# Modulation pieces moved forward in a mixer's weight stream, modulation sums in column tiles, load and first norm in one block

**Profile.** How to read it: one execution, slowest core, us unless ns; L and a number is a source line. 1 busy time by engine, 2 the same in 40 slices (tenths; PEclk the granted TensorE clock), 3 DMA queues, 4 the chain that set the end, 5 groups by cost and what they waited for, 6 DMA issues and landing times. The chain is left out here.

```text
span 2574.7 us, 33036 instructions
## 1 busy us (share of the span) xinstructions
PE 2231.8 (87%) x13846; PEld 1496.7 (58%) x13847; DVE 730.0 (28%) x1350; ACT 440.9 (17%) x925; POOL 0.2 (0%) x4
## 2 busy tenths in 40 slices
PE   3966899979987998989988889988978956989997
PEld 2755788867875443444423244324447845678886
DVE  3555222344632120011212120112123247422112
ACT  1222100012322111111121211121121122211001
POOL 0000000000000000000000000000000000000000
PEclk9988999989997999999999999999988959579998
DMA  7434466644531976869899999799963620013440
GB/s 288 166 123 147 162 243 240 229 163 161 161 104 68 355 276 216 305 217 352 287 352 397 408 375 348 252 407 374 354 217 131 231 82 1 1 65 114 156 156 17
DMA packets 221679, 559.96 MB, mean 217 GB/s; under 512 B 12752, under 2 KB 111824, under 8 KB 212048
## 3 DMA queue, kind: packets, MB, share of 16 engines
q1 hardware_dynamic: 214528, 547.26, 58.8%
q10 hardware_dynamic: 6992, 10.29, 1.2%
HBM read 556.47 MB, written 1.05 MB: 217 GB/s over the span
## 5 line engine op out<-in xcount | busy, mean ns | idle before, releaser
L1491 PE MATMUL ps<-hT,ring 128*128 128x256 f32 x1408 | 319.1, 386 | 15.5 <-PEq L368 13.7
L1491 PEld LDWEIGHTS ps<-hT,ring 128*128 128x128 f32 x1408 | 272.5, 194 | 55.4 <-issue 14.4
L1837 PE MATMUL ps<-ring,experts_xg 128*32 128x256 f32 x4608 | 269.2, 385 | 28.7 <-issue 15.7
L2039 DVE TENSOR_TENSOR experts_h<-experts_h,experts_u 128x1024 f32<-128x1024 f32 (+1 forms) x64 | 67.0, 1088 | 673.5 <-ACT experts_h L2001 673.5
L1837 PEld LDWEIGHTS ps<-ring,experts_xg 128*32 128x32 f32 x4608 | 157.7, 111 | 134.2 <-issue 38.7
L1830 PE MATMUL ps<-ring,experts_xg 128*64 128x512 f32 (+1 forms) x768 | 167.5, 578 | 39.8 <-DMA ring<-in_moe_w 20.5
L669 PE MATMUL ps<-hT,ring 128*128 128x256 f32 (+1 forms) x704 | 149.1, 400 | 40.2 <-DMA ring<-in_w_in 26.5
L1844 PE MATMUL ps<-ring,experts_xg 128*128 128x512 f32 x352 | 157.9, 601 | 15.8 <-issue 12.5
L1894 PE MATMUL ps<-ring,experts_hT 128*32 128x512 f32 x1152 | 170.0, 593 | 0.0
L1504 PE MATMUL ps<-ffn_h,ring 128*128 128x256 f32 x704 | 160.7, 382 | 0.0
L669 PEld LDWEIGHTS ps<-hT,ring 128*128 128x128 f32 (+1 forms) x704 | 116.3, 183 | 69.1 <-DMA ring<-in_w_in 27.9
(11 more groups left out here) (395 smaller groups left out, 2352.4 us busy)
## 6 DMA issues: line engine op xcount, KB each, us to landing
ring<-in_moe_w SPq DMA_DIRECT2D x336, 1024.0 KB, 6.5
ring<-in_ada_w SPq DMA_DIRECT2D x48, 1024.0 KB, 5.4
ring<-in_w_in SPq DMA_DIRECT2D x33, 1024.0 KB, 5.3
ring<-in_ffn_w SPq DMA_DIRECT2D x33, 1024.0 KB, 9.5
ring<-in_w_ada SPq DMA_DIRECT2D x24, 1024.0 KB, 7.1
ring<-in_w_up SPq DMA_DIRECT2D x22, 1024.0 KB, 5.0
ring<-in_w_out SPq DMA_DIRECT2D x12, 1024.0 KB, 5.9
ring<-in_w_down SPq DMA_DIRECT2D x11, 1024.0 KB, 4.7
```

What stands on the lines that cost most here:

```text
L1491: mm = pe.matmul(up(i, j), w[:, k, (i % CT) * P:(i % CT + 1) * P], K.hT[:, k, :], start=(k == 0), stop=(k == KT - 1))
L1837: mm = pe.matmul(K.ps[32 * j:32 * j + 32, 4 + r // 2, (r % 2) * 256:(r % 2 + 1) * 256], xg[:, k, 32 * t:32 * t + 32], w[:, kk, 256 * c:256 ...
L2039: v = dve.tensor_tensor(h[:, T, 0:w_], h[:, T, 0:w_], u_sb[:, T, 0:w_], ALU.mult)
```

**Starting point.**

| what | value |
|---|---|
| median of 3 runs (lowest, highest) | 2583.71 us (2572.59, 2588.66) |
| the profiled execution: its own time, its span | 2576.95 us, 2574.7 us |
| TensorE matmuls busy | 2231.8 us (87% of the span) |
| VectorE busy | 730.0 us (28%) |
| ScalarE busy | 440.9 us (17%) |
| bytes moved, mean rate | 559.96 MB, 217 GB/s |
| experts, L1894: matmuls of 128 rows on 32 columns of the array, 512 moving columns | 1152 of them, mean 593 ns, together 170.0 us busy |
| mixer 0 (55.4 to 310 us, with the norm behind it): TensorE, VectorE busy; DMA share | 203.01 us, 116.05 us; 0.43 |
| dense FFN (310 to 575 us): TensorE, VectorE busy; DMA share | 251.66 us, 86.48 us; 0.61 |

**Computes.**

```python
sh_m, sc_m, g_m, sh_f, sc_f, g_f = split(silu(c) @ ada_w[l] + ada_b[l], 6)    # ada_w[l]: 1024 x 6144
h  = rmsnorm(x, mix_norm_g[l]) * (1 + sc_m) + sh_m
q, k, v, ... = split(h @ w_in[l])                      # 1024 x 3016, four kinds of attention
x  = x + g_m * (concat(o_a, o_b, o_c, o_d) @ w_out[l])
hn = rmsnorm(x, ffn_norm_g[l]) * (1 + sc_f) + sh_f
x  = x + g_f * ffn(hn)       # layer 0 dense; layer 1 eight experts; the third layer gated with a convolution
```

**Change tried.** It has five parts: (1) `phase_load` and the first `phase_norm` become one block, `phase_start`, in which TensorE multiplies layer 0's first eight blocks itself, by a broadcast column of `silu(c)` in four column tiles of 32, and norm work runs beside it; (2) all other modulation sums go by `ada_rows` (four column tiles, 512 moving columns each), a ScalarE copy to SBUF, and `ada_columns` (four matmuls with 4 columns) in place of `ada_sum`; (3) in the mixers the modulation blocks stand earlier in the stream and in VectorE's order, and each third has an accumulator of its own; (4) the blocks of the dense FFN go beside the first 9 of its 11 column groups; (5) `phase_project` sums each third as soon as it is in.

```diff
-    def ada(l, i):
+    def ada(l, i, reader="dve"):
...
-            for args in share(beside, c0 // CW, ff // CW):
+            for args in share(beside, c0 // CW, BESIDE) if c0 // CW < BESIDE else ():
...
     for i in range(KT):
-        ada(0, i)
+        ada(0, i, reader="pe")
...
-FRONT_ITEMS = [("qi", 0), ("ki", 1), ("qlat", 1), ("kvlat", 1), ("qa", 1), ("ka", 1), ("mla", 1), ("va", 2), ("qd", 2),
-               ("kd", 2), ("vd", 2), ("qc", 2), ("kc", 0), ("vc", 0)]
+FRONT_ITEMS = [("qi", 1), ("ki", 1), ("qlat", 2), ("kvlat", 2), ("qa", 1), ("ka", 1), ("mla", 1), ("va", 1), ("qd", 1),
+               ("kd", 1), ("vd", 1), ("qc", 1), ("kc", 1), ("vc", 1)]
...
+def ada_rows(K, pe, acc, bank):
+    for j in range(4):
+        mm = pe.matmul(K.ps[32 * j:32 * j + 32, bank, :], K.a("ones")[:, 0:32], acc[:, 512 * j:512 * (j + 1)],
+                       start=True, stop=True)
+    return mm
+
+def ada_columns(K, pe, rows, bank, at, start):
+    for c in range(4):
+        mm = pe.matmul(K.ps[:, bank, at + 4 * c:at + 4 * c + 4], rows[:, c * P:(c + 1) * P], K.a("ident")[:, 0:P:32],
+                       start=(start and c == 0), stop=True, skip_group_check=True)
+    return mm
...
-def phase_load(K, A):
+def phase_start(K, A):
...
+                def piece(k):
+                    st.wait(pe, mine[k])
+                    w = st.view(mine[k], 1, ADA_W)[:, 0, :]
+                    for q in range(4):
+                        mm = pe.matmul(K.ps[32 * q:32 * q + 32, 1, :], K.silu_c[:, k:k + 1].to_broadcast([P, 32]),
+                                       w[:, 512 * q:512 * (q + 1)], start=(k == 0), stop=(k == KT - 1))
+                    st.free(mm, mine[k])
+                pe.wait_ge(s("silu"), 1)
+                for k in range(4):
+                    piece(k)
+                pe.wait_ge(s("const"), 32)
...
+                for k in range(4, KT):
+                    piece(k)
...
# phase_project
-                    pe.wait_ge(s("thirds"), 1)
                     for b in range(2):
-                        mm = ada_sum(K, pe, acc[:, b, :], 7, b * 16, start=(b == 0))
+                        pe.wait_ge(s("third"), b + 1)
+                        ada_rows(K, pe, acc[:, b, :], 4 + b).then_inc(s("rows"), 1)
+                    for b in range(2):
+                        pe.wait_ge(s("row"), b + 1)
+                        mm = ada_columns(K, pe, rows[:, b, :], 7, b * 16, start=(b == 0))
...
# phase_mixer
-        acc = sb("acc", [P, ADA_W])
+        acc = sb("acc", [P, len(thirds), ADA_W])
...
-                    for _ in range(n):
-                        if x % KT == 0 and x > 0:
-                            dve.wait_ge(s("summed"), x // KT)
-                        ada_accumulate(K, dve, link, *mods[x], [acc[:]])
+                    for x in range(done[0], min(done[0] + n, len(mods))):
+                        ada_accumulate(K, dve, link, *mods[x], [acc[:, x // KT, :]])
...
-                mod(1)
+                mod(2)
                 for T in range(NT):
...
-                mod(1)
+                mod(2)
                 adds(0)
                 adds(1)
                 mod(1)
...
+                mod(2)
+                bias(0)
                 mod(1)
-                bias(0)
-                top_round(0)
                 bias(1)
                 high(0)
-                mod(1)
-                top_round(1)
+                top_round(0)
                 bias(2)
...
# phase_ffn: one unit of sums per step, rows in one step, columns in the next
+                    if i - 1 in units:
+                        u = list(units).index(i - 1)
+                        pe.wait_ge(s("row"), u + 1)
+                        ada_columns(K, pe, rows, 6, 16 * units[i - 1], start=(u == 0)).then_inc(s("summed"), 1)
+                    if i in units:
+                        x = [units[i] in third[2] for third in thirds].index(True)
+                        pe.wait_ge(s("third"), x + 1)
+                        ada_rows(K, pe, acc[:, units[i], :], 7).then_inc(s("rows"), 1)
```

More of the change, by code:

```diff
@@ L189, in share @@
     return things[len(things) * x // n:len(things) * (x + 1) // n]
+BESIDE = 9
 def plan_stream(K, A):
@@ L198, in cols @@
         st.add((0, kt, width, w_tiles(w, c0, width)))
-    def ada(l, i):
+    def ada(l, i, reader="dve"):
         w, j, k = K.ada_w[l], i // KT, i % KT
-        st.add((0, 1, ADA_W, w[k * P:(k + 1) * P, j * ADA_W:(j + 1) * ADA_W].unsqueeze(1)), reader="dve")
+        st.add((0, 1, ADA_W, w[k * P:(k + 1) * P, j * ADA_W:(j + 1) * ADA_W].unsqueeze(1)), reader=reader)
     def mixer(l):
@@ L295, in ada_sum, with ada_finish_columns @@
     return mm
+def ada_rows(K, pe, acc, bank):
[8 more added lines that the diff above has]
+    return mm
+def ada_finish_columns(K, dve, link, sums):
+    nc_ = ADA_W // P
+    for l, v, j, bank, at in sums:
+        c0 = j * nc_
+        dve.tensor_tensor(K.mod[l][:, v, c0:c0 + nc_].rearrange("p (j c) -> p j c", j=4),
+                          K.ps[:, bank, at:at + nc_].rearrange("p (c j) -> p j c", j=4),
+                          K.v(f"ada_b{l}")[:, c0:c0 + nc_].rearrange("p (j c) -> p j c", j=4), ALU.add)
+    ada_gains(K, dve, link, sums)
 def ada_finish(K, dve, link, sums):
@@ L305, in ada_finish, with ada_gains @@
                           ALU.add)
+    ada_gains(K, dve, link, sums)
+def ada_gains(K, dve, link, sums):
     link(dve.memset(K.scratch1[:], 1.0))
@@ L311, in ada_finish, with sb @@
                                          in1=K.v(name), op0=ALU.add, op1=ALU.mult)
-def phase_load(K, A):
-    nc = K.nc
+def phase_start(K, A):
+    nc, st = K.nc, K.stream
+    mine = [st.take() for _ in range(KT)]
+    nc_ = ADA_W // P
     with ExitStack() as ctx:
-        s = K.signals("load")
-        acc = ctx.enter_context(nc.sbuf_tensor("ada0_acc", [P, ADA_W], F32))
+        s = K.signals("start")
+        def sb(name, shape):
+            return ctx.enter_context(nc.sbuf_tensor(f"start_{name}", shape, F32))
+        sq = sb("sq", [P, KT, L])
+        rs = sb("rs", [P, 3, L])
+        rows = sb("rows", [P, 512])
         with nc.Block() as block:
@@ L324, in _ @@
                 act.dma_start(K.vec[:], A["vecs"]).then_inc(s("vec"), 16)
-                act.dma_start(K.ca[:], A["const_a"]).then_inc(s("in"), 16)
+                act.dma_start(K.xT[:], A["xT"].rearrange("(k p) t -> p k t", p=P)).then_inc(s("x"), 16)
+                act.dma_start(K.ca[:], A["const_a"]).then_inc(s("const"), 16)
                 act.dma_start(K.row[:], bass.AP(tensor=A["rows"].tensor, offset=0, ap=[[0, P], [1, WIDTH_R]]))\
-                   .then_inc(s("in"), 16)
-                act.dma_start(K.xT[:], A["xT"].rearrange("(k p) t -> p k t", p=P)).then_inc(s("in"), 16)
+                   .then_inc(s("const"), 16)
@@ L329, in _ @@
                 act.wait_ge(s("vec"), 16)
                 act.activation(K.silu_c[:, 0:8], K.v("c"), ACT.Silu).then_inc(s("silu"), 1)
-                act.activation(K.silu_c[:, 8:24], K.v("c2"), ACT.Silu).then_inc(s("silu"), 1)
-                act.wait_ge(s("in"), 48)
+                act.activation(K.silu_c[:, 8:24], K.v("c2"), ACT.Silu)
+                act.wait_ge(s("x"), 16)
+                for k in range(KT):
+                    act.activation(sq[:, k, :], K.xT[:, k, :], ACT.Square).then_inc(s("sq"), 1)
@@ new lines, in _ @@
+                act.wait_ge(s("ms"), 1)
+                act.activation(rs[:, 1, :], rs[:, 0, :], ACT.Sqrt).then_inc(s("root"), 1)
+                act.wait_ge(s("rows"), 1)
+                act.activation(rows[:], K.ps[:, 1, :], ACT.Copy).then_inc(s("row"), 1)
+                act.wait_ge(s("scaled"), KT)
+                act.wait_ge(s("gain"), 1)
+                for k in range(1, KT, 2):
+                    act.activation(K.hT[:, k, :], sq[:, k, :], ACT.Identity, bias=K.mod[0][:, 0, k:k + 1],
+                                   scale=K.gain[0][:, 0, k:k + 1])
@@ L334, in _ @@
+                act.wait_ge(s("const"), 32)
             @block.tensor
             def _(pe):
-                pe.wait_ge(s("in"), 48)
-                pe.wait_ge(s("acc"), 1)
-                ada_sum(K, pe, acc, 7, 0, True).then_inc(s("mod"), 1)
+                def piece(k):
[5 more added lines that the diff above has]
+                    st.free(mm, mine[k])
@@ new lines, in _ @@
+                pe.wait_ge(s("silu"), 1)
+                for k in range(4):
+                    piece(k)
+                pe.wait_ge(s("const"), 32)
+                for k in range(KT):
+                    pe.wait_ge(s("sq"), k + 1)
+                    mm = pe.matmul(K.ps[:, 0, 0:L], K.a("ones"), sq[:, k, :], start=(k == 0), stop=(k == KT - 1))
+                mm.then_inc(s("sum"), 1)
+                for k in range(4, KT):
+                    piece(k)
+                pe.wait_ge(st.freed[mine[-1] % RING], mine[-1] // RING + 1)
@@ L340, in _ @@
+                pe.sem_inc(s("rows"), 1)
+                pe.wait_ge(s("row"), 1)
+                for c in range(4):
```

(124 more changed lines are left out.)

**Forecast.** TensorE's order was taken to bound the kernel in all touched stages. Savings of 16 + 36 + 4 + 9 + 9 + 4 = 78 us, less 4 us for VectorE, gave 2510 us, range 2475 to 2550 us.

**Outcome.** New time over old: 0.9713, so faster.

The changed kernel takes 2507.46 us (median of 4 runs, 2490.39 to 2511.66) against 2583.81 us before. The ratio is 0.9713, with a 95% interval of 0.9685 to 0.9742: faster by 2.9%, or 76 us. The profiled execution took 2503.35 us, its span is 2501.5 us.

What follows compares the result with a forecast made beforehand.

Steps and rivals of the forecast that it cites:

- 30 us of the 36.2 us of waits: Mixer 0: earlier reading by VectorE frees ring slots, taking 30 us of TensorE's 36.2 us wait for projection weights.
- 6 us more from matmuls that ran slower behind the gaps: Mixer 0: some 6 us more saved, because matmuls behind the waits for weights ran slower.
- 16 us shorter: Start: the first projection begins 16 us earlier, near 39 us in place of 55.43 us.
- the norm's root would be ready when the last block lands: Start: eight blocks land as before, the last near 31.6 us, and the norm's root is ready by then.
- The forecast of 39 us: Start: the time near which TensorE's first projection was to begin.
- 6 us behind 31.6 us: Start: behind the last block, about 2 us of matmuls, 2 us for copy and turn, 2 us for gain and shift.
- The sums in the dense FFN: Dense FFN: a sum takes some 2 us in place of 4.4, saving 9 us of 17.70 us.
- The sums behind the third layer's projections: Third layer's projections: 9 us saved of 13.78 us, as sums get shorter and one of two comes early.
- The 4 us for mixer 1: Mixer 1: 4 us saved, as it has half as many blocks as mixer 0.
- 4 us for the mixers' sums: Both mixers: their modulation sums give 4 us.
- The 4 us that VectorE was to give back: VectorE: 4 us lost, as seven blocks of 2.35 us stand ahead of its first scores where four stood.
- The strongest way to the other side: Mixer 0: blocks not landed, VectorE stalls; 16 blocks cost TensorE 96 us against 38 us saved elsewhere: 2642 us.

**Why the prediction held in the total, and where its steps missed.**

The main cause of the 76 us is mixer 0, the attention phase of the first layer, in which VectorE now reads its modulation blocks earlier, so that TensorE waits less for weights. With both mixers put back as they were and all else changed, the kernel took 2547.77 us, 40.3 us more than the changed one. The prediction had said that TensorE waits there for projection weights because ring slots are held by modulation blocks that VectorE has not reached, and that earlier reading frees them: 30 us of the 36.2 us of waits, and 6 us more from matmuls that ran slower behind the gaps. The runs bear the mechanism out. The waits fell from 36.2 to 11.4 us, that is by 24.8 us; with the 16 blocks left out they were gone. Four projections ran behind a gap before:

```profile
145.24 5.97 PE L669 MATMUL ps<-hT,ring 128*128 128x256 f32 x16 [5.70 <-DMA ring<-in_w_in]
...
171.50 6.49 PE L669 MATMUL ps<-ring,hT 128*128 128x256 f32 x16 [10.71 <-DMA ring<-in_w_in]
...
197.84 5.28 PE L669 MATMUL ps<-hT,ring 128*128 128x256 f32 x16 [9.76 <-DMA ring<-in_w_in]
...
221.44 5.42 PE L669 MATMUL ps<-hT,ring 128*128 128x256 f32 x16 [8.91 <-DMA ring<-in_w_in]
```

They now take 3.6 to 3.7 us, and one behind the wait that is left takes 6.57 us: 5.5 us in all. The sums give 3.2 us, and 4.1 us come at the mixer's head, where the same matmuls up to the first latent projection took 19.00 in place of 23.05 us at a mean granted clock of 0.89 in place of 0.73; with the mixers put back they were short too, so that belongs to the new start. That makes 37.6 of the mixer's 39.6 us.

What the prediction did not separate is which part of the change does it. It is VectorE's order, with the second accumulator that this order needs (the two were not tried apart). In two runs with the blocks at their old places in the weight stream, which differ only in the mixers' bodies, mixer 0 took 232.4 us with the old body and 193.4 us with the new one, and 3.2 us of that are the sums. With the blocks at nearly their old places and the load that comes in two parts in the ring slot that it has in the changed kernel, mixer 0 took 184.3 us with no wait for weights, against 197.3 us in the changed kernel, and the kernel 2499.73 us. Moving the blocks forward in the stream thus cost 13 us in mixer 0: it put the value weights into the slot of the 6th block, which VectorE reads only behind the latent norm, and left the 11.4 us wait. VectorE's earlier order under the new stream was not tried: by the orders as written, a value projection would wait for a slot that VectorE frees only after scores that stand behind that projection.

The start was forecast 16 us shorter and was 8.4 us shorter. The step that failed is that the norm's root would be ready when the last block lands: the input landed at 26.75 us and the constants and rows at 32.5 us, beside the eight blocks of 1 MB whose loads were issued from 0.74 to 9.42 us, and the norm's sum and then the last four blocks stand behind that wait in TensorE's order. The root was ready at 39.6 us. With the ring held after four blocks until the constants were in, the sum began at 21.56 us and the projection at 41.45 us in place of 47.03 us. The forecast of 39 us also stood 1.4 us above its own terms (6 us behind 31.6 us); the chain behind the last block measured 7.5 us in that run.

The sums in the dense FFN were to give 9 us: they fell from 17.70 to 8.06 us, 9.6 us, and the stretch by 8.1 us, as waits for FFN weights rose from 1.8 to 6.8 us. A sum takes 2.0 us, as forecast. The four column tiles do run side by side: 32 records of 605 ns, 19.4 us in all, show as 4.26 us busy (the ends of matmuls are modelled in the profile, so the factor is rough). The Trainium skill says as much (TensorEngine Tiling (Array Packing), Theoretical Speedup: up to four times for a dimension of 32), and the trace agrees.

The sums behind the third layer's projections were to give 9 us and gave 6.6 us (13.78 to 7.22 us). Two steps failed. No sum comes early: TensorE takes both only after its last projection, at 2012.40 us. And a sum was put at 2 us there too, but it takes 3.6 us: the granted clock was 0.50 over them (0.98 in the FFN's stretch), and a row matmul took 1061 ns where it took 605 ns in the FFN. The old sums, 6.9 us each there, ran at 0.50 as well.

The 4 us for mixer 1 and 4 us for the mixers' sums came to 6.4 us (3.2 us in the stretch of mixer 1, its sums included, and 3.2 us of sums in mixer 0). The 4 us that VectorE was to give back do not show: no wait of TensorE for VectorE is longer than 0.3 us in mixer 0. The strongest way to the other side, VectorE stalled for blocks that have not landed, did not happen either: it read the blocks of mixer 0 without a wait for a transfer.

So that 2510 us came so near to 2507.46 us is in part luck. After the 4 us for VectorE the forecast was 74 us; the touched stretches gave 65.9 us, with the start's gain put 8 us too high and that of the projections' sums 2 us. The two traces differ by 73.2 us, and the 7.3 us between are in stretches that the change does not touch, above all the 9.7 us of the window attention, which are no effect of the change. The medians differ by 76 us, and single executions of the kernel before alone differ by 22 us (2568.93 to 2590.8 us in 13 runs).

**What to carry to other kernels.**

When several readers share one ring, a wait of the busiest engine for its data may be another engine's late read: look at what the issuing queue waits for (145 us for VectorE here), and move that reader's calls before touching the order of the stream. Here the reader's new calls took 39 us out of mixer 0, and the stream's new order put 13 us back. Follow each wait to the slot and to the item that held it seven places earlier. When an edit in one place makes a loop elsewhere slower, compare that stage's "issue" waits and the instruction queue's packets before judging the edit by the total.

**What the runs showed of the hardware that was not expected.**

With nothing changed but the order of loads in the mixers, the blocks back at their old places, the experts, 500 us later, were 77 us slower in the profile (1181.5 against 1104.4 us), and all 10 runs of that kernel lie far above the changed one (2560.34 to 2583.95 us). TensorE's idle time without a named cause rose by 59 us in the experts, and over the execution the instruction queue moved 26 packets and 0.42 MB more, about 16 KB each. What differs in the experts' loop is what TensorE adds to a register before a wait on a ring slot. With one load moved so that these sums were as in the changed kernel, and the load order otherwise still the old one, both were back (134 packets, experts 1105.0 us). The sums in the loop are not enough, though: the kernel with both mixers put back has the same load order and the same loop as the kernel that lost there, and took 1103.8 us in the experts with 134 packets; the two differ in the mixers that stand ahead. That the loss comes from fetching instructions around the loop's branches is thus likely, and that it hangs on where the loop comes to lie among TensorE's instructions rather than on their number in it; no run shows that place directly. The Trainium skill has the rule (Runtime: NRT & Kernel Launch, Instruction fetch mechanics): instructions come in blocks of 16 KB, and a taken branch to a block that is not held must wait for its fetch. The size of the added packets agrees with it.

The window attention, the same instructions in each kernel, took 63.6 to 73.3 us in the executions profiled here, at mean granted clocks of 0.62 to 0.50 (0.50 is the lower of the clock's two levels, 1.2 GHz): nearly 10 us between two traces went with the clock, with no change of code.
